# Retrieval stage of a hybrid decoder step: the choice for the samples' neighbour unit moved ahead of the samples' dot products, and the last up rows gathered into single lent buffers

**Trace summary.** The page is one execution under the profiler, slowest core; times in us unless marked ns, Lnnn a source line. Parts: engine busy times, 40 slices in busy tenths (PEclk is TensorE's granted clock), DMA queues, the critical chain, the costliest instruction groups (busy, mean ns, idle before and its releaser), DMA issues.

```text
span 2038.1 us, 20951 instructions
## 1 busy us (share of the span) xinstructions
PE 1229.0 (60%) x6679; PEld 729.6 (36%) x6679; DVE 1376.5 (68%) x3357; ACT 432.6 (21%) x924; POOL 1057.1 (52%) x1104
## 2 busy tenths in 40 slices
PE   5999998597688787675376758723225232232334
PEld 3766666466566455343143335400001000000000
DVE  3999932676777655688766775677677776777531
ACT  4123434502332211333100212111101010110000
POOL 1022210002545655666655665667576777777754
PEclk9999998698889888787688879965666666666567
DMA  9465654466989999999999999999899999999987
GB/s 298 125 224 196 216 199 123 161 224 222 398 318 378 403 398 394 404 403 399 407 395 400 369 405 395 400 408 410 317 410 385 408 409 410 410 409 409 402 340 283
DMA packets 260312, 696.11 MB, mean 342 GB/s; under 512 B 23727, under 2 KB 109831, under 8 KB 259103
## 3 DMA queue, kind: packets, MB, share of 16 engines
q0 software_dynamic: 149760, 545.33, 67.9%
q1 hardware_dynamic: 109330, 148.91, 21.6%
q10 hardware_dynamic: 1112, 0.53, 0.1%
HBM read 685.74 MB, written 9.08 MB: 341 GB/s over the span
## 4 chain that ended last, share of the span: by engine, by line
DMA 25%; POOL 17%; DVE 12%; issue 11%; PE 9%; DVEq 1%; ACT 1%; POOLq 0%; SPq 0%; ACTq 0%
DMA arena<-in_expert_up_dram,rows 17%; POOL arena L2040 9%; POOL arena L2020 8%; DMA arena<-in_expert_down_dram,expert 7%; DVE arena L2700 6%; PE ps L2361 4%; PE ps L2393 2%; PE ps L2572 1%; DMA arena<-mod_scratch 1%; PE ps L2369 1%; DVE arena L2747 1%; DVEq L2641 1%; DMA arena<-in_expert_down_dram,sample 1%; DVE arena L2648 0%; DVE arena L2647 0%
## 5 line engine op out<-in xcount | busy, mean ns | idle before, releaser
L2700 DVE CUSTOM_DVE_ANT_0 arena<-arena,ps 128x1024 f32<-128x1024 f32 x512 | 611.2, 1218 | 279.3 <-DMA arena<-in_expert_down_dram,expert 269.3
L2361 PE MATMUL ps<-arena 128*32 128x512 f32 x2048 | 366.5, 850 | 631.4 <-DMA arena<-in_expert_up_dram,rows 631.4
L2040 POOL DMA_INDIRECT arena<-in_expert_up_dram,rows x512 | 488.7, 955 | 311.6 <-PE ps L2361 147.7
L2020 POOL DMA_INDIRECT arena<-in_expert_down_dram,expert x512 | 491.8, 961 | 221.4 <-issue 143.7
L2361 PEld LDWEIGHTS ps<-arena 128*32 128x32 f32 x2048 | 75.0, 136 | 855.4 <-issue 855.2
L2393 PE MATMUL ps<-arena 128*128 128x264 f32 (+1 forms) x1344 | 329.9, 405 | 31.1 <-ACT arena L2099 19.1
L2393 PEld LDWEIGHTS ps<-arena 128*128 128x128 f32 x1344 | 266.2, 202 | 103.2 <-issue 22.0
L736 PE MATMUL ps<-arena 128*128 128x256 f32 (+1 forms) x640 | 154.7, 397 | 0.8 <-ACT arena L541 0.8
L2060 ACT ACTIVATE arena<-arena 128x8 f32<-128x8 f32 x65 | 13.5, 208 | 578.2 <-DVE arena L2700 578.0
L736 PEld LDWEIGHTS ps<-arena 128*128 128x128 f32 x640 | 122.1, 195 | 35.4 <-issue 13.6
L470 POOL TENSOR_TENSOR arena<-arena 128x512 f32<-128x512 f32 x16 | 20.6, 1285 | 180.6 <-DVE arena L1111 180.6
(11 more groups left out here) (472 smaller groups left out, 1762.1 us busy)
## 6 DMA issues: line engine op xcount, KB each, us to landing
arena<-in_w_in_dram SPq DMA_DIRECT2D x42, 1024.0 KB, 15.8
arena<-in_w_ada_dram SPq DMA_DIRECT2D x32, 512.0 KB, 5.7
arena<-in_w_query_dram SPq DMA_DIRECT2D x16, 1024.0 KB, 17.8
arena<-in_w_ada_dram SPq DMA_DIRECT2D x8, 1024.0 KB, 18.6
arena<-in_w_ada_final_dram SPq DMA_DIRECT2D x16, 512.0 KB, 5.1
arena<-in_expert_down_dram,expert POOLq DMA_INDIRECT x512, 12.3
arena<-in_expert_up_dram,rows POOLq DMA_INDIRECT x512, 12.1
out_dram<-arena SPq DMA_DIRECT2D x13, 512.0 KB, 3.3
```

The lines of the kernel that those rows point to most:

```text
L2020: G.indirect_dma_start(U[i], None, down, bass.IndirectOffsetOnAxis(ap=at, axis=0))\
L2040: G.indirect_dma_start(Vr[r][j], None, up, bass.IndirectOffsetOnAxis(ap=at, axis=0))\
L2361: last = mm(ps[32 * j:32 * j + 32, c, :], Z[:, j, m, :], Vr[r][4 * half + j][:, c * 512:(c + 1) * 512], start=(p % 4 == 0 and m == 0), sto ...
L2700: V.tensor_tensor_reduce(U[i], U[i], row, 1.0, 0.0, ALU.mult, ALU.add, dots[n % 2][:, j:j + 1]).then_inc(s_uused, 1)
```

**Timings so far.**

| | before |
|---|---|
| median of 3 runs | 2039.15 us (2037.86 to 2039.32) |
| time of the profiled execution | 2039.9 us |
| its span | 2038.1 us |
| busy: PE, DVE, POOL, ACT | 1229.0, 1376.5, 1057.1, 432.6 us |
| gathers: down, up | 512 and 512 on the page's rows, 0.96 us each to issue on POOL |
| moved by DMA | 696.11 MB, mean 342 GB/s |

**Computes.**

```python
qv = (xb @ w_query).astype(f32).reshape(PEER_BLOCK, PEER_HEADS, 2, PEER_DHALF)
s = jnp.einsum('thsd,hskd->thsk', qv, keys)
sv, si = lax.top_k(s, PEER_TOPK)
cand = sv[:, :, 0, :, None] + sv[:, :, 1, None, :]
cidx = si[:, :, 0, :, None] * PEER_NKEYS + si[:, :, 1, None, :]
fv, fi = lax.top_k(cand.reshape(...), PEER_TOPK)
eidx = jnp.take_along_axis(cidx.reshape(...), fi, axis=-1)
g = jax.nn.softmax(fv, axis=-1)
u = expert_down[eidx]
act = jax.nn.gelu(jnp.einsum('thkd,td->thk', u, xb).astype(f32), approximate=False) * g
v = expert_up[eidx]
return jnp.einsum('thk,thkd->td', act.astype(v.dtype), v)
```

**Change tried.** Three things change. First, at the place of the samples VectorE runs `topk(i + 1)` before `products(step_of[S])` instead of after it, and ScalarE runs the matching softmax before the gelu. Second, the two sets of up buffers give way to a table of single buffers: the steps before the last four keep their 8 own ones. Third, step 61 takes lent buffers 0 to 7 (the last twelve down buffers in the order of their gathers), step 62 lent 8 to 11 and then 0 to 3, step 63 its own 8, and step 64 lent 4 to 7 and then own 0 to 3. A lent buffer is waited for in pairs, by the count of down rows read; a reused one by the half step that read it before.

```diff
@@ -1817,7 +1817,6 @@
     NU1 = len(first_U)
     last = GATE * MORE % NU1
     ring2 = [NU1, NU1 + 1] + [(last + k) % NU1 for k in range(NU1)]
-    Vr = [rows[0:VR], all_U[0:VR]]
     U, U_sem, U_free, used, count = [], [], [], {}, {}
     for i in range(GATE * NSTEP):
         s = i % NU1 if i < MORE * GATE else ring2[(i - MORE * GATE) % len(ring2)]
@@ -1826,13 +1825,20 @@
         U.append(all_U[s])
         U_sem.append((s, 16 * count[s]))
 
-    second = [n for n in range(NSTEP) if n >= NSTEP - LAG and (n - (NSTEP - LAG)) % 2]
     at_step = {n: [n - LAG] for n in range(LAG, NSTEP)}
     at_step[NSTEP - 1] = list(range(NSTEP - 1 - LAG, NSTEP))
     at_step[1] = [at_step.pop(LAG)[0]]
-    V_of = [1 if n in second else 0 for n in range(NSTEP)]
-    V_use = [1 + sum(V_of[m] == V_of[n] for m in range(n)) for n in range(NSTEP)]
-    V_before = [max([m for m in range(n) if V_of[m] == V_of[n]], default=None) for n in range(NSTEP)]
+    own = [(0, j) for j in range(VR)]
+    lent = [(1, j) for j in range(12)]
+    V_rows = {n: own for n in range(NSTEP)}
+    V_rows.update({NSTEP - 4: lent[0:8], NSTEP - 2: lent[8:12] + lent[0:4], NSTEP - 1: lent[4:8] + own[0:4]})
+    last_twelve = [U[GATE * NSTEP - 12 + j] for j in range(12)]
+    V_use, V_before, seen = {}, {}, {}
+    for n in range(NSTEP):
+        for j, b in enumerate(V_rows[n]):
+            V_before[n, j] = seen[b][-1] if b in seen else None
+            seen.setdefault(b, []).append((n, j))
+            V_use[n, j] = len(seen[b])
     block_done = [2 * (step_of[16 * b + 15] + 1) for b in range(NB)]
     samples_done = 2 * (step_of[S] + 1)
     close_at = {units.index(2 * PH + 2): 1, units.index("samples") + 3: NB, units.index("samples") + 5: 0,
@@ -1874,7 +1880,7 @@
 
     s_rows, s_const, s_pc = sem("pr_rows"), sem("pr_const"), sem("pr_pc")
     s_U = [sem(f"pr_U{j}") for j in range(len(all_U))]
-    s_V = [[sem(f"pr_V{r}{j}") for j in range(VR)] for r in range(2)]
+    s_V = [[sem(f"pr_V{r}{j}") for j in range(n)] for r, n in ((0, VR), (1, 12))]
     s_top, s_uused, s_vused = sem("pr_top"), sem("pr_uused"), sem("pr_vused")
     s_nmax, s_exp, s_gelu, s_act, s_acts = (sem("pr_" + n) for n in ("nmax", "exp", "gelu", "act", "acts"))
     s_eft, s_idxT, s_actT, s_Z, s_sd = (sem("pr_" + n) for n in ("eft", "idxT", "actT", "Z", "sd"))
@@ -1901,6 +1907,11 @@
     def weights(name, i):
 
         return mem(SLOTS[slot_of[at_piece[name, i]]], *((4, 512) if name in ("glu", "bra") else (KD, 256)))
+
+    def V_at(n, j):
+
+        r, b = V_rows[n][j]
+        return last_twelve[b] if r else rows[b]
 
     def by_two(x):
         return x.rearrange("p (g r) n -> p g r n", g=2)
@@ -2022,23 +2033,26 @@
 
             def gather_up(n):
 
-                g, r = steps[n], V_of[n]
+                g = steps[n]
                 if g != S and g % 4 == 0:
                     pool.wait_ge(s_idxT, g // 4 + 1)
                     pool.sem_inc(s_gatep, 1)
-                if r and V_before[n] is None:
-                    pool.wait_ge(s_uused, GATE * NSTEP)
-                    pool.sem_inc(s_gatep, 1)
                 for j in range(VR):
-                    if j % 4 == 0 and V_before[n] is not None:
-                        pool.wait_ge(s_vused, 2 * V_before[n] + 1 + j // 4)
+                    r, b = V_rows[n][j]
+                    if r and V_before[n, j] is None:
+                        if j % 2 == 0:
+                            pool.wait_ge(s_uused, GATE * NSTEP - 12 + b + 2)
+                            pool.sem_inc(s_gatep, 1)
+                    elif j % 4 == 0 and V_before[n, j] is not None:
+                        m, k = V_before[n, j]
+                        pool.wait_ge(s_vused, 2 * m + 1 + k // 4)
                         pool.sem_inc(s_gatep, 1)
                     if g == S:
                         at = idxS[:, j:j + 1]
                     else:
                         at = idxT[(g // 4) % 2][:, VR * (g % 4) + j:VR * (g % 4) + j + 1]
-                    G.indirect_dma_start(Vr[r][j], None, up, bass.IndirectOffsetOnAxis(ap=at, axis=0))\
-                        .then_inc(s_V[r][j], 16)
+                    G.indirect_dma_start(V_at(n, j), None, up, bass.IndirectOffsetOnAxis(ap=at, axis=0))\
+                        .then_inc(s_V[r][b], 16)
 
             for n in range(NSTEP):
                 gather_down(n)
@@ -2299,8 +2313,8 @@
             late = front()
             for i, u in enumerate(units):
                 if u == "samples":
+                    softmax(i + 2, (i + 1) % 2)
                     gelu(step_of[S])
-                    softmax(i + 2, (i + 1) % 2)
                     act.wait_ge(s_xs, 2)
                     for j in range(GATE):
                         act.wait_ge(s_acts, 1)
@@ -2353,20 +2367,21 @@
                 elif half == 0 and g != S and g % 16 == 0 and g:
                     pe.wait_ge(s_blkrd, closings.index(g // 16 - 1) + 1)
                 for j in range(4):
-                    pe.wait_ge(s_V[r][4 * half + j], 16 * V_use[n])
+                    r, b = V_rows[n][4 * half + j]
+                    pe.wait_ge(s_V[r][b], 16 * V_use[n, 4 * half + j])
                 if g != S:
                     m = 2 * (g % 4) + half
                     for c in range(2):
                         for j in range(4):
                             last = mm(ps[32 * j:32 * j + 32, c, :], Z[:, j, m, :],
-                                      Vr[r][4 * half + j][:, c * 512:(c + 1) * 512],
+                                      V_at(n, 4 * half + j)[:, c * 512:(c + 1) * 512],
                                       start=(p % 4 == 0 and m == 0), stop=(p % 4 == 3 and m == 7))
                 else:
                     for j in range(4):
                         k = 4 * half + j
                         pe.wait_ge(s_sd, k + 1)
                         for c in range(2):
-                            last = mm(ps[0:NS, 2 + c, :], sdiag[:, k, :], Vr[r][k][:, c * 512:(c + 1) * 512],
+                            last = mm(ps[0:NS, 2 + c, :], sdiag[:, k, :], V_at(n, k)[:, c * 512:(c + 1) * 512],
                                       start=(k == 0), stop=(k == GATE - 1))
                 last.then_inc(s_vused, 1)
 
@@ -2883,8 +2898,8 @@
             topk(1)
             for i, u in enumerate(units):
                 if u == "samples":
+                    topk(i + 1)
                     products(step_of[S])
-                    topk(i + 1)
                     weight(step_of[S])
                     continue
                 n, b = step_of[2 * u], u // PH
```

**Predicted.** The prediction took the kernel as DMA-bound from about 1200 us to the end, its queue running dry twice: 10.5 us at the samples plus 5.7 us in the tail make 16.2, so 2039.15 - 16.2 = 2023 us, between 2018.5 and 2029.

**After the run.** Change in run time: -0.5%.

| | before | after |
|---|---|---|
| median in the same comparison, 7 runs each | 2037.86 us (2034.73 to 2039.32) | 2027.22 us (2023.12 to 2033.01) |
| time of the profiled execution | 2039.9 us | 2033.01 us |
| its span | 2038.1 us | 2031.2 us |

The ratio is 0.995, with a 95% interval of 0.9935 to 0.9965: the change takes 10.6 us off the median, and by the interval between 7.1 and 13.2 us. The forecast was 2023 us, so 16.2 us less than 2039.15.

A forecast was written before the change was run, and what follows sets the result against it.

The forecast's parts named there:

- DMA in flow bounds the end: From about 1200 us to the end DMA binds; full windows move 402 to 410 GB/s, four 512 KB gathers take 5.1 us.
- The tail, 5.7 us: At the end, step 61 follows step 60 at once with lent buffers; last sum at 2017.6 us instead of 2023.35.
- a new wait of some 5 us: In the tail, step 62's second half waits for step 61's first; about 10 us of queued gathers keep DMA busy.
- The hole at the samples, 10.5 us by the DMA share: GpSimd's 12.97 us wait for indices goes; the hole is 10.4 us by DMA share, taken as 10.5 us gained.
- the 10.2 us forecast: Choice of the next unit's experts, moved into VectorE's 10 us idle; samples' products then start about 1 us late.
- nothing is given back: Both gains, at the samples and in the tail, lie on the path setting the end and add up to 16.2 us.
- the way to the other side: Late samples' gelu and sums hold up 8 own up buffers, tail waits drain the queue: about 2044 us; slower by over 0.2%: 0.03.
- The clock, "a microsecond": On the last sums, the clock may take or give a microsecond.
- the samples' term: The 10.5 us forecast from closing the hole at the samples.

**Why the prediction was right in direction and range, and too large.**

The main cause of the measured 10.6 us is what was forecast: the retrieval stage is bound by the gathers' DMA, and the change closed the two places where its queue ran dry because GpSimd stood still. GpSimd's wait of 12.97 us for the indices behind the samples became 0.30, and its wait of 10.72 us for TensorE in the tail went. With only the samples' order changed the kernel took 2033.69 us against 2038.71 (ratio 0.9972, 0.9957 to 0.9987), and with only the tail changed 2035.68 (0.9981, 0.9965 to 0.9996). From the samples' first gather to the last sum the two parts are worth 6.65 and 5.62 us, and both together 12.2. The forecast was 16.2 us.

**That DMA in flow bounds the end: right.** Four gathers' rows kept landing every 5.1 us, and every landing behind a closed hole moved forward with it. Against the samples' first gather the first product behind the samples stands 4.4 us earlier, those from the fourth on 6.4 to 7.5, and the last ones ahead of the tail still 6.5.

**The tail, 5.7 us: right, 5.62 measured.** It had been taken from landings: the last sum before the gap, plus eight halves at 5.1 us. The prediction also expected a new wait of some 5 us, for the sums of step 61's first half, that DMA would not feel. It named step 62 for it; by the code it is step 63, while step 62 waits for step 60's sums. Neither wait came to anything: GpSimd stood for 0.88 us at step 62 and for nothing at step 63, and DMA moved 408 to 411 GB/s from 1970 to 2000 us. So that the queue would cover a wait of 5 us there was not put to the test.

**The hole at the samples, 10.5 us by the DMA share: this step failed; 6.65 us measured.** A mean over 16 engines is not the time at which rows land. In the kernel before, the share fell to 0.06 to 0.07, what one engine of 16 makes, at 1462 us, and TensorE's last sum ahead of the hole began only near 1466; the missing share before that made no sum later. The landings themselves, in the trace of before, already said 7.2 us: 12.3 us from the last sum ahead of the hole to the fourth product behind it, against 5.1 in flow. The kernel with the new order moved 10.0 us' worth of bytes more at the hole, yet landings moved by 6.65 us. The choice also did not take the 10.2 us forecast: it waited 3.64 us for its softmax, which ScalarE does behind work that hangs on TensorE, so the samples' products started 4.1 us later than before and not 1 us later, and slowed four gather issues to 1.7 to 2.0 us each. That left a slower window of 333 GB/s in place of the hole, and is likely part of why 6.65 and not 7.2 us were won; no run shows its share.

The Trainium skill says in "DMA: Bandwidth & Descriptors", "Why a DMA increments its semaphore by 16 and not by 1", that the engines of one DMA finish independently and only the full count of 16 means that all data has landed; its section "Latency and other measured facts" says that engines 7 and 15 are usually slower than the rest. The trace agrees with the first (0.06 of share for 4 us while TensorE waits); which engine is the late one, or whether it is a single one, no run here shows.

**That nothing is given back: right, though the page looks otherwise.** The prediction gave as the way to the other side that the shifted order would hold up the up buffers at the samples' sums and open a new hole there. GpSimd's longest wait for these sums did grow, from 3.5 to 6.8 us, and in the page's slice 31 the flow fell from 385 to 364 GB/s. But with only the order changed the products led by 6.61 us ahead of that dip and by 6.65 behind it. And with the samples' sums halved in both orders, so that this wait shrank to 2.9 us or to none, the last sum still led by 6.65 us, and the products ahead of it by 5.6 to 6.4, not by 9 to 10.

**The clock, "a microsecond": it took 1.4 to 1.7 in the profiled execution.** The last sum ran at a granted clock of 1.00 (2.4 GHz) and took 1.92 us before; after, at 0.54, near the lower level of 1.2 GHz, it took 3.62. TensorE had idled 3.05 us before it, against 1.70. The tail's sums alternate between the two times in both kernels, and which one comes last has changed; by the sum's own time that is 1.7 us, by the span behind the last sum's start 1.4. With only the tail changed the last sum was slow too (3.59 us), with only the order changed it was not (1.92). So 6.65 + 5.62 less 1.4 to 1.7 gives 10.6 to 10.9 us, beside a measured 10.6. So close an agreement is in part luck: the interval runs from 7.1 to 13.2 us, and the clock of the last sum is known for one execution of each kernel only.

That the time, 2027.22 us, fell inside the range of 2018.5 to 2029 is owed to its width: the samples' term alone was 3.85 us too large, and the clock took more than was allowed for.

One theory of the size fell too: that only the idle time of a late engine, 5 us behind the others, counts. GpSimd was made to stop twice in the changed kernel until VectorE had taken six, or all eight, of the products under way. The two stops together cost 7.5 and 11.9 us, more than the theory allowed (0 to 2, 6 to 8). The share that these stops lacked, read from their traces, is near to what they cost: 3.7, 5.1, 6.1 and 7.4 us missing against 3.2, 4.4, 5.3 and 6.5 lost. So the mean share was far off where it had stood at one engine's level for 4 to 5 us (9.9 against 6.65 at the samples, 7.4 against 5.62 in the tail), and nearly right where it had for 1 to 2. A plainer account comes within 0.3 to 2.6 us of all six: a wait costs its length less what is queued. Waits of 10.7 to 13.8 us cost 5.1 to 7.2 us less than their length, waits of 6.0 and 8.5 us, with a shorter queue, 2.7 and 3.2 less. How much of the rest is the late engine and how much the slow restart stays open.

**What to carry to other kernels.**

Where DMA bounds a stage and a gap in its flow is to be closed, price the gap by landings: the time from the last consumer of a row ahead of it to the first one behind it from which the usual spacing holds again (here the fourth), less the time in flow. That gave 5.7 us ahead of the run for the tail (5.62 measured) and, afterwards, 7.2 for the samples (6.65). The issuer's wait overstated all six holes, by 2.7 to 7.2 us. The mean DMA share overstated them too, by as little as 0.5 and as much as 3.2 us: take it as an upper bound. When a part of the gain seems to vanish in a later dip of the share, look whether the landings behind the dip have lost their lead, or shrink that dip in both kernels, before believing it.

**What the runs showed of the hardware that was not expected.**

- A drained queue takes time to fill its flow again. After a stop of GpSimd DMA moved 283 to 328 GB/s for six us, at a share of 0.8 to 1.0, and after the samples' hole in the kernel before 262 to 332 GB/s for six us (1471 to 1477), where full flow is 401 to 410. Why, no run shows.
- Products with both inputs in SBUF, taken back to back every 1.14 us, doubled the time that GpSimd needs to issue a gather: 1.99 us against 0.94. Products at the same spacing whose second input is in PSUM did not (0.94 us beside those from 1538 to 1542 us in the kernel before). The back-to-back spacing matters as well: in the kernel before, the same samples' products came 1.28 us apart, and the gathers beside them took 0.97 us. The Trainium skill, "SBUF — State Buffer", "Who interferes with whom", says that a VectorE instruction with two SBUF inputs contends with a GpSimd instruction that reads SBUF. The trace agrees: these gathers read their indices from SBUF. The rows, from the kernel after and then from the kernel before:

```profile
1456.16 1.22 DVE L2715 CUSTOM_DVE_ANT_0 arena<-arena 128x1024 f32<-128x1024 f32 x1
...
1457.31 1.22 DVE L2715 CUSTOM_DVE_ANT_0 arena<-arena 128x1024 f32<-128x1024 f32 x1
1457.35 1.99 POOL L2054 DMA_INDIRECT arena<-in_expert_up_dram,rows  x1 [0.30 <-issue]
...
1458.45 1.22 DVE L2715 CUSTOM_DVE_ANT_0 arena<-arena 128x1024 f32<-128x1024 f32 x1
```

```profile
1453.49 1.22 DVE L2700 CUSTOM_DVE_ANT_0 arena<-arena 128x1024 f32<-128x1024 f32 x1
1454.56 0.97 POOL L2040 DMA_INDIRECT arena<-in_expert_up_dram,rows  x1 [0.30 <-issue]
...
1454.77 1.22 DVE L2700 CUSTOM_DVE_ANT_0 arena<-arena 128x1024 f32<-128x1024 f32 x1
```

- That cost little: the sum behind those gathers stood 1.0 us later against the samples' first gather than in the kernel before (1466.06 - 1438.73 against 1461.23 - 1434.87), though GpSimd itself had lost over 3 us.
